# Decoder layer kernel: the squares of two norms are added in pairs on Pool before TensorE sums them

## Chip, cores, metric

One Trainium2 chip, all 8 cores. Each core computes one of the 8 sequences of the batch (2048 tokens, width 1024) with its own copy of the weights; the cores exchange nothing. The metric is the device time of the slowest core in microseconds, as the median of several runs.

## What is computed

One layer of a decoder, with a norm at its end. Cut to what matters here:

```python
def _rmsnorm(x, gain):
    xf = x.astype(jnp.float32)
    xf = xf * lax.rsqrt(jnp.mean(xf * xf, axis=-1, keepdims=True) + EPS)
    return xf.astype(x.dtype) * gain

def _swiglu(x, w_gate_up, w_down):
    a, b = jnp.split(x @ w_gate_up, 2, axis=-1)
    return (jax.nn.silu(a) * b) @ w_down

h = h + 0.5 * _swiglu(_rmsnorm(h, ffn1_norm[l]), ffn1_w_gate_up[l], ffn1_w_down[l])
h = h + _mixer(_rmsnorm(h, mix_norm[l]), ...)
h = h + 0.5 * _swiglu(_rmsnorm(h, ffn2_norm[l]), ffn2_w_gate_up[l], ffn2_w_down[l])
return _rmsnorm(h, final_norm)
```

The mixer is a gated linear recurrence (HGRN2) and a dilated attention side by side, joined by gates and an output projection. It starts from the norm of h.

## The kernel before

**Layout.** The hidden state h stands transposed in SBUF as `hT[128, 4, 8, 512]` in float32: 4 tiles of 512 tokens (index tt), and in each 8 chunks of 128 channels (index c or m). Tokens are columns, so the sum of squares over the channels of a token runs over partitions and chunks. TensorE does it: for each chunk ACT squares a tile of 128x512 into bf16 (`sq`, two buffers), and a product of the all-ones matrix `ones_bf` with it adds into PSUM bank 7. Eight such "sum products" make the sum of one token tile, and every partition holds it. Then ACT takes the logarithm (`lnv`) and the exponential with scale -0.5, which gives 1/rms in another bank, and VectorE multiplies the 8 chunks of h by it and by the gain ("apply"). This is norm_sum (L422) and norm_apply (L447). Norm 0 is ahead of the first feed-forward part, norm 1 behind it (it feeds the mixer, into `xnT`), norm 2 ahead of the second, norm 3 at the end (in place, each half of a tile's chunks is then stored by SP). In norm 3 the last token tile is cut in two halves of 256 tokens (norm_parts, L418).

**The feed-forward tails.** ffn_stream (L495) works the 22 groups of 128 hidden channels in three portions. Each has gate and up products, and down products that VectorE adds to h (`down`, L533). In the last portion, of 8 hidden groups, the down products go token tile by token tile: for tile tt and chunk m, 8 products of 128x512 (`bank<-s_actT,s_wd ... x8`), then one VectorE operation `s_hT<-bank,s_hT`. When a chunk is added, the norm behind may square it. So the last portion of down products runs beside norm 1 (the first tail, about 435 to 511 us) or norm 3 (the second tail, about 1682 us to the end). The down products rotate over four banks.

**What sets the order.** All of it is written as streams, Python generators that yield one small piece at a time. `Prog.schedule` (L182) takes at each step the stream whose next piece could start first by its model of the engines, plus the stream's bias and an extra that a piece may set:

```python
key = self.start_of(s.chunk) + s.bias + s.extra
```

The order so found is written into five fixed instruction queues, and semaphores do the waiting. The norm sums of the two tails have a bias of -700 ns: a sum product is taken ahead of a down product even if it is ready up to 0.7 us later. In the model an ACT operation of 512 columns costs 593 ns and a Pool operation of this size 1270 ns. `place` (L313) gives an SBUF address to a buffer and makes it wait for whatever used the same bytes. In the first tail the mixer's first projections (`bank<-s_xnT,s_whg`, 32 products) are woven in; behind it, on bank 7 too, comes hg_vog (L660), whose first products are `bank<-s_whg,s_xnT`.

Of the kernel before, what the change touches and what calls it, by code (L numbers as in the profile page):

```python
# [8 lines left out]
F32 = mybir.dt.float32  # L9
# [31 lines left out]
def toks(*shape):  # L41
    if len(shape) == 1:
        return [Tok() for _ in range(shape[0])]
    return [toks(*shape[1:]) for _ in range(shape[0])]
# [230 lines left out]
def build_program():  # L275
# [18 lines left out]
    with ExitStack() as st:  # L294
# [123 lines left out]
        def norm_parts(inplace):  # L418
            last = ((3, 0, 256), (3, 256, 512)) if inplace else ((3, 0, 512),)
            return ((0, 0, 512), (1, 0, 512), (2, 0, 512)) + last  # L420

        def norm_sum(tag, inplace, rbanks):  # L422
            for i, (tt, lo, hi) in enumerate(norm_parts(inplace)):
                n_ = hi - lo
                rb = rbanks[i % len(rbanks)]
                for c in range(8):
                    yield "h%s_%d_%d_%d" % (tag, c, tt, lo)
                    h_ = box["hT"]
                    costs = {"act": 593.0, "dve": 690.0, "pool": 1270.0} if tag == "0" else {"act": 0.0}
                    arrive = hT_t[c][tt].tw  # L430
                    eng = min(costs, key=lambda e: max(P.clk[e], arrive) + costs[e])
                    if eng == "act":
                        ACT(sq[c % 2][:, 0:n_], h_[:, tt, c, lo:hi], AF.Square, ht(c, tt, lo, hi), [sq_t[c % 2]], n_)
                    else:
                        TT(eng, sq[c % 2][:, 0:n_], h_[:, tt, c, lo:hi], h_[:, tt, c, lo:hi], ALU.mult, ht(c, tt, lo, hi), [sq_t[c % 2]], costs[eng])
                    yield None
                    MM(banks[7][:, 0:n_], ones_bf[:], sq[c % 2][:, 0:n_], c == 0, c == 7, [sq_t[c % 2], ones_t], [bt[7]], n_)
                    yield None
# [154 lines left out]
        def hg_proj():  # L593
# [8 lines left out]
            sog = [place("sog%d" % i, [128, 512], BF16, X0 + 12288 + i * 1024, sog_t[i]) for i in range(2)]  # L602
            rmask = place("rmask", [128, 512], BF16, X0 + 14336, rmask_t)
            dcs = [place("dcs%d" % i, [128, 8], F32, X0 + 15360 + i * 32, dcs_t[i]) for i in range(2)]
            vt = [place("v%d" % i, [128, 4, 512], BF16, X0 + 98304 + i * 4096, v_t[i]) for i in range(2)]
            ring["hg"] = (qg, kg, sog, dcs, vt, qg_t, kg_t, sog_t, dcs_t, v_t)
            P.events.add("hg_ready")
            whg_sb, whg_t = ring["whg"]
# [51 lines left out]
        def hg_vog():  # L660
# [3 lines left out]
            B = 7  # L664
            To, To_t = lnv[:], lnv_t
            yield "norm1_done"
            for tt in range(4):
                yield "xn1_%d" % tt
                if tt >= 2:
# [599 lines left out]
```

How the kernel before makes its waits and increments, by code:

```python
        def run(e, h):  # L234
            waited = {}
            for i, o in enumerate(prog.ops[e]):
                for ev in o["waits"]:
                    if ev[0] == "E":
                        sem, val, key = prog.esem[ev[1]], prog._resolve(ev), ("E", ev[1])
                    else:
                        sem, val, key = ev[1].h, ev[2], ("D", id(ev[1]))
                    if waited.get(key, 0) >= val:
                        continue
                    waited[key] = val
                    h.wait_ge(sem, val)
                if o["fn"] is None:
                    continue
                inst = o["fn"](h)
                if o["kind"] == "d":
                    inst.then_inc(o["ds"].h, 16)
                elif i in prog.needed[e]:
                    inst.then_inc(prog.esem[e], 1)
```

## Time and profile before

| what | us |
|---|---|
| median of 3 runs | 1764.04 (1762.62 to 2040.31) |
| the profiled execution, its own time | 1762.94 |
| span of its slowest core (core 3) | 1761.4 |
| spans of the 8 cores | 1756.0 to 1761.4 |
| TensorE busy in the span | 1670.6 (95%) |
| VectorE, ACT, Pool busy | 770.4, 622.7, 168.1 |

The profile shows one execution on its slowest core. The execution's own time is 1.5 us above the span; what is gained or lost in the span is taken to move it one for one. Of the three runs two agree with the profiled one (1762.62 and 1764.04) and one lies far above. The granted clock is 0.987 to 0.988 of full speed on all cores. In the traces "PE" is TensorE, "DVE" VectorE. A row of a timeline has the start and the length in us, the engine, the line of the helper that recorded the operation, what it writes and reads, and in brackets how long the engine was idle before it and who ended that.

### The profile page before, as it was taken

To read this page: it belongs to the slowest core of one execution; us is meant where nothing else is said; L and a number is where in the kernel's file an instruction comes from. 1 tells how busy PE (TensorE), PEld (TensorE's weight loads), DVE (VectorE), ACT (ScalarE), POOL (GpSimd) and SP (SyncE) were. 2 spreads that over 40 slices of the span, in tenths; PEclk is the share of its full clock that TensorE was granted. 3 is DMA by queue.
4 is the path that set the end of the run, shared out by engine and by line. 5 is a ranking of instruction groups with operands and counts; after the bars stand their busy time and mean duration, and the time that the engine had idled before them with its cause. 6 is when DMAs were issued, how large, how long until landed. Compare 5 with 4: busy or idle time off the path is not lost.

```text
span 1761.4 us, 25726 instructions; the slowest of 8 cores (1756.0 to 1761.4 us)
## 1 busy us (share of the span) xinstructions
PE 1670.6 (95%) x8556; PEld 763.5 (43%) x8556; DVE 770.4 (44%) x1249; ACT 622.7 (35%) x1042; POOL 168.1 (10%) x316
## 2 busy tenths in 40 slices
PE   5999999999979898899999999799999999999996
PEld 2444444444434444444444444344434444444444
DVE  4414223222655576664555445654542332232246
ACT  4310110111535665666575575523331011101133
POOL 3100101100003333200000000000010000000000
PEclk9999999999999999999999999899999999999999
DMA  8520427320240001032122212552032132222104
GB/s 231 78 36 13 66 37 120 60 36 13 96 126 7 13 7 19 1 55 46 34 34 39 46 31 46 144 131 36 1 54 49 25 54 36 37 42 45 23 37 156
DMA packets 29600, 95.17 MB, mean 54 GB/s; under 512 B 3232, under 2 KB 5408, under 8 KB 26912
## 3 DMA queue, kind: packets, MB, share of 16 engines
q0 software_dynamic: 23472, 65.19, 21.9%
q1 hardware_dynamic: 6000, 28.34, 4.5%
q8 instruction: 73, 1.20, 0.3%
q14 instruction: 55, 0.45, 0.1%
HBM read 133.52 MB, written 16.78 MB: 85 GB/s over the span
## 4 chain that ended last, share of the span: by engine, by line
PE 85%; ACT 5%; issue 3%; DVE 3%; DMA 2%; POOL 1%; DVEq 0%; ACTq 0%; POOLq 0%
PE bank L336 84%; DMA s_hT<-xT 1%; ACT s_fin L342 1%; ACT s_lnv L342 1%; PE bank L339 1%; ACT s_sq L342 1%; ACT s_T L342 1%; POOL s_Sb L351 1%; DVE s_tmp L345 1%; ACT L342 1%; DVE s_hT L348 0%; DVE s_xnT L348 0%; DVE s_S L348 0%; ACT s_vT L342 0%; DVE s_T L644 0%
## 5 line engine op out<-in xcount | busy, mean ns | idle before, releaser
L336 PE MATMUL bank<-s_xnT,s_wgu 128*128 128x512 bf16 x2816 | 619.2, 381 | 5.2 <-DVE s_xnT L348 4.6
L336 PEld LDWEIGHTS bank<-s_xnT,s_wgu 128*128 128x128 bf16 x2816 | 276.0, 98 | 343.1 <-issue 15.7
L342 ACT ACTIVATE s_sg<-bank 128x512 f32<-128x512 f32 x176 | 105.1, 597 | 657.6 <-PE bank L336 654.6
L345 DVE TENSOR_TENSOR s_actT<-s_sg,bank 128x512 bf16<-128x512 f32 x176 | 120.8, 687 | 456.8 <-PE bank L336 456.8
L336 PE MATMUL bank<-s_actT,s_wd 128*128 128x512 bf16 (+1 forms) x1472 | 314.9, 370 | 0.0
L336 PE MATMUL bank<-s_xnT,s_watt 128*128 128x512 bf16 x1152 | 284.1, 383 | 13.5 <-ACT s_qR L342 4.6
L348 DVE SCALAR_TENSOR_TENSOR s_hT<-bank,s_hT 128x512 f32<-128x512 f32 (+1 forms) x232 | 156.0, 673 | 198.6 <-PE bank L336 198.3
L336 PEld LDWEIGHTS bank<-s_actT,s_wd 128*128 128x128 bf16 x1472 | 142.9, 98 | 153.6 <-issue 0.7
L336 PEld LDWEIGHTS bank<-s_xnT,s_watt 128*128 128x128 bf16 x1152 | 104.9, 98 | 136.5 <-issue 30.9
L336 PE MATMUL bank<-s_xnT,s_wm 128*128 128x512 bf16 x512 | 127.3, 383 | 6.7 <-ACT s_sA L342 6.0
L345 DVE TENSOR_TENSOR s_tmp<-bank,s_bias 128x512 f32<-128x512 f32 (+1 forms) x200 | 104.5, 553 | 55.9 <-PE bank L336 40.2
L342 ACT ACTIVATE s_sq<-s_hT 128x512 bf16<-128x512 f32 (+1 forms) x120 | 71.3, 599 | 152.9 <-DVE s_hT L348 130.2
L342 ACT ACTIVATE s_pT<-s_tmp 128x512 bf16<-128x512 f32 (+1 forms) x160 | 94.0, 601 | 53.5 <-DVE s_tmp L345 53.0
L336 PE MATMUL bank<-s_xnT,s_whg 128*128 128x512 bf16 x384 | 95.1, 386 | 0.7 <-ACT s_v L342 0.4
L336 PEld LDWEIGHTS bank<-s_xnT,s_wm 128*128 128x128 bf16 x512 | 48.7, 98 | 64.0 <-issue 11.4
L336 PE MATMUL bank<-s_sq,s_ones_bf 128*128 128x512 bf16 (+1 forms) x136 | 50.6, 381 | 27.1 <-ACT s_sq L342 14.0
L348 DVE SCALAR_TENSOR_TENSOR s_xnT<-s_hT,s_vecs,bank 128x512 bf16<-128x512 f32 x96 | 66.3, 741 | 16.3 <-ACT bank L342 16.3
L360 POOL DMA_DIRECT2D s_wgu<-wgu x44 | 23.3, 530 | 490.2 <-PE bank L336 490.0
L342 ACT ACTIVATE s_sA<-bank 128x512 f32<-128x512 f32 x64 | 38.1, 595 | 74.1 <-PE bank L336 71.6
L345 DVE TENSOR_TENSOR s_acc<-s_acc,bank 128x512 f32<-128x512 f32 x64 | 54.6, 889 | 21.4 <-PE bank L336 21.2
L351 POOL TENSOR_SCALAR s_Sb<-s_S,s_dcs 128x128 bf16<-128x128 f32 x112 | 47.9, 429 | 163.0 <-DVE s_S L348 100.9
L336 PE MATMUL bank<-s_mT,s_wo 128*128 128x512 bf16 x256 | 60.4, 379 | 0.0
(87 smaller groups left out, 1163.7 us busy)
## 6 DMA issues: line engine op xcount, KB each, us to landing
s_wgu<-wgu POOLq DMA_DIRECT2D x44, 512.0 KB, 5.3
s_wd<-wd POOLq DMA_DIRECT2D x44, 256.0 KB, 10.4
s_watt<-watt POOLq DMA_DIRECT2D x36, 256.0 KB, 3.9
hsp<-s_hT SPq DMA_DIRECT2D x4, 2048.0 KB, 6.4
s_hT<-hsp SPq DMA_DIRECT2D x4, 2048.0 KB, 25.3
s_hT<-xT POOLq DMA_DIRECT2D x6, 1024.0 KB, 27.2
outT<-s_hT SPq DMA_DIRECT2D x6, 1024.0 KB, 3.9
s_whg<-whg POOLq DMA_DIRECT2D x8, 512.0 KB, 20.2
```

The costliest lines, as they stand in the source:

```text
L336: P.op("pe", lambda h: h.matmul(out, lhsT=lhsT, rhs=rhs, start=start, stop=stop, skip_group_check=skip), reads, writes, mm_ns(n))
L339: P.op("pe", lambda h: h.transpose(out, in_, ident_), reads, writes, mm_ns(128))
L342: P.op("act", lambda h: h.activation(out=out, in_=in_, func=func, **kw), reads, writes, act_ns(n), TABLES.get(func))
L345: P.op(eng, lambda h: h.tensor_tensor(out=out, in0=in0, in1=in1, op=op), reads, writes, ns)
L348: P.op("dve", lambda h: h.scalar_tensor_tensor(out=out, in0=in0, scalar=scalar, in1=in1, op0=op0, op1=op1), reads, writes, ns)
L351: P.op(eng, lambda h: h.tensor_scalar(out=out, in0=in0, scalar1=s1, scalar2=s2, op0=op0, op1=op1), reads, writes, ns)
L360: return lambda h: h.dma_start(out=out, in_=in_)
```

## The change

In the two tails (norms 1 and 3) norm_sum no longer lets TensorE sum every chunk. ACT writes the squares in float32 (`sqp`, four buffers of 512 columns, or `sqf`, eight of 256 on the same bytes), Pool adds the two of a pair of chunks into bf16 (`sqx`: the two old `sq` and two new buffers), and one sum product takes the pair. A tile has 4 sum products instead of 8. Only the last half tile of norm 3 keeps the old way, one ACT square and one sum product per chunk, now over four buffers. A new extra of 700 ns lies on the squares and sum products behind each sum product except a tile's last, so that it undoes the bias of -700. The new buffers lie where the mixer's `v` buffers are later, whose `place` is put off until norm 1 is done, and on the bytes of the first attention bias buffer.

```diff
         def norm_sum(tag, inplace, rbanks):
+            tail = tag in ("1", "3")
+            sqf, sqx, sqf_t, sqx_t = [], list(sq), toks(8), list(sq_t)
+            nf = nx = 0
...
                     h_ = box["hT"]
+                    if tail:
+                        if not sqf:
+                            sqf = [place("sqf%s_%d" % (tag, k), [128, 256], F32, X0 + 98304 + k * 1024, sqf_t[k]) for k in range(8)]
+                            sqp = [place("sqp%s_%d" % (tag, k), [128, 512], F32, X0 + 98304 + k * 2048, ()) for k in range(4)]
+                            ex_t = toks(2)
+                            sqx += [place("sqx%s_%d" % (tag, k), [128, 512], BF16, X0 + 106496 + k * 1024, ex_t[k]) for k in range(2)]
+                            sqx_t += ex_t
+                        last = tag == "3" and hi == 512 and lo
+                        if last:
+                            x = nx % 4
+                            nx += 1
+                            ACT(sqx[x][:, 0:n_], h_[:, tt, c, lo:hi], AF.Square, ht(c, tt, lo, hi), [sqx_t[x]], n_)
+                            yield None
+                        else:
+                            f = nf % 4 if n_ == 512 else nf % 8
+                            nf += 1
+                            src, src_t = (sqp[f], sqf_t[2 * f:2 * f + 2]) if n_ == 512 else (sqf[f], [sqf_t[f]])
+                            ACT(src[:, 0:n_], h_[:, tt, c, lo:hi], AF.Square, ht(c, tt, lo, hi), [src_t], n_)
+                            yield None
+                            if c % 2 == 0:
+                                half = (src, src_t)
+                                continue
+                            x = nx % 4
+                            nx += 1
+                            TT("pool", sqx[x][:, 0:n_], half[0][:, 0:n_], src[:, 0:n_], ALU.add, [half[1], src_t], [sqx_t[x]], 1270.0 * n_ / 512)
+                            yield None
+                        MM(banks[7][:, 0:n_], ones_bf[:], sqx[x][:, 0:n_], c == (0 if last else 1), c == 7, [sqx_t[x], ones_t], [bt[7]], n_)
+                        P.extra = 700.0 if c < 7 else (0.0 if last else 0.0)
+                        yield None
+                        continue
...
-            vt = [place("v%d" % i, [128, 4, 512], BF16, X0 + 98304 + i * 4096, v_t[i]) for i in range(2)]
+            vt = []
...
             yield "norm1_done"
+            vt.extend(place("v%d" % i, [128, 4, 512], BF16, X0 + 98304 + i * 4096, v_t[i]) for i in range(2))
```

How the queues change. On TensorE in the second tail, from its first down products on; `s_wd` marks down products, `s_ones_bf` sum products (`s_sq` and the two `s_sqx` are the four buffers that they read). Before:

```order
L336 MATMUL bank<-s_actT_125,s_wd_126 128x512 x16
L336 MATMUL bank<-s_sq,s_ones_bf 128x512
L336 MATMUL bank<-s_actT_125,s_wd_126 128x512 x8
L336 MATMUL bank<-s_sq,s_ones_bf 128x512
L336 MATMUL bank<-s_actT_125,s_wd_126 128x512 x8
```

Now:

```order
L336 MATMUL bank<-s_actT_139,s_wd_140 128x512 x32
L336 MATMUL bank<-s_sq,s_ones_bf 128x512
L336 MATMUL bank<-s_actT_139,s_wd_140 128x512 x16
L336 MATMUL bank<-s_sq,s_ones_bf 128x512
L336 MATMUL bank<-s_actT_139,s_wd_140 128x512 x16
L336 MATMUL bank<-s_sqx_0_153,s_ones_bf 128x512
L336 MATMUL bank<-s_actT_139,s_wd_140 128x512 x16
L336 MATMUL bank<-s_sqx_1_154,s_ones_bf 128x512
L336 MATMUL bank<-s_actT_139,s_wd_140 128x512 x24
```

A sum product stood one chunk's down products behind the chunk that it sums; now two chunks' down products lie between a pair and its sum. The first tail has the same pattern. In its last tile the last two sum products stand behind all down products, both before and now.

On TensorE at the end of the second tail, from the last sum products of the third token tile to the end of the queue, where the down products are those of the half tiles (128x256):

```order
L336 MATMUL bank<-s_sqx_0_153,s_ones_bf 128x512
L336 MATMUL bank<-s_actT_139,s_wd_140 128x256 x24
L336 MATMUL bank<-s_sqx_1_154,s_ones_bf 128x512
L336 MATMUL bank<-s_actT_139,s_wd_140 128x256 x32
L336 MATMUL bank<-s_sq,s_ones_bf 128x256
L336 MATMUL bank<-s_actT_139,s_wd_140 128x256 x8
L336 MATMUL bank<-s_sq,s_ones_bf 128x256
L336 MATMUL bank<-s_sqx_0_153,s_ones_bf 128x256
L336 MATMUL bank<-s_actT_139,s_wd_140 128x256 x8
L336 MATMUL bank<-s_sqx_1_154,s_ones_bf 128x256
L336 MATMUL bank<-s_actT_139,s_wd_140 128x256 x16
L336 MATMUL bank<-s_sq,s_ones_bf 128x256 x2
```

Then follow, one by one, the last five groups of 8 down products with the last six sum products, of which two close the queue. Before, nearly every group of 8 or 16 half-width down products had its sum product behind it.

On VectorE at the very end of the kernel; `bank,s_hT` is the adding of down products, `s_hT,s_vecs,bank` an apply. Before:

```order
L348 SCALAR_TENSOR_TENSOR s_hT_119<-s_hT_119,s_vecs,bank 128x256
L348 SCALAR_TENSOR_TENSOR s_hT_119<-bank,s_hT_119 128x256
L348 SCALAR_TENSOR_TENSOR s_hT_119<-s_hT_119,s_vecs,bank 128x256
L348 SCALAR_TENSOR_TENSOR s_hT_119<-bank,s_hT_119 128x256
L348 SCALAR_TENSOR_TENSOR s_hT_119<-s_hT_119,s_vecs,bank 128x256 x10
```

Now:

```order
L348 SCALAR_TENSOR_TENSOR s_hT_133<-s_hT_133,s_vecs,bank 128x512
L348 SCALAR_TENSOR_TENSOR s_hT_133<-bank,s_hT_133 128x256
L348 SCALAR_TENSOR_TENSOR s_hT_133<-s_hT_133,s_vecs,bank 128x512
L348 SCALAR_TENSOR_TENSOR s_hT_133<-s_hT_133,s_vecs,bank 128x256 x16
```

Behind the last add stood 10 half-width applies; now one apply of the tile before and 16 half-width ones stand there. On Pool 16 adds come in each tail, in the first tail between the two products `s_kg` of the recurrence. Between the tails, from the first `bank<-s_whg,s_xnT` products to the second tail's first down product, all five queues hold the same instructions in the same order as before.

## Rows read from the trace of the kernel before

**Rows 1.** The page: span, busy time (share, instructions), last chain by engine

```profile
span 1761.4 us, 25726 instructions; the slowest of 8 cores (1756.0 to 1761.4 us)
...
PE 1670.6 (95%) x8556; PEld 763.5 (43%) x8556; DVE 770.4 (44%) x1249; ACT 622.7 (35%) x1042; POOL 168.1 (10%) x316
...
PE 85%; ACT 5%; issue 3%; DVE 3%; DMA 2%; POOL 1%; DVEq 0%; ACTq 0%; POOLq 0%
```

**Rows 2.** TensorE's waits (total us, times, longest): first tail, second tail, its half-width part

```profile
PE bank L336 <- ACT s_sq L342: 3.1, 4, 1.3
...
PE bank L336 <- ACT s_sq L342: 5.9, 13, 1.0
...
PE bank L336 <- ACT s_sq L342: 5.3, 11, 1.0
```

**Rows 3.** Timeline, two neighbouring sum products of the first tail

```profile
444.94 0.38 PE L336 MATMUL bank<-s_sq,s_ones_bf 128*128 128x512 bf16 x1
...
446.88 0.38 PE L336 MATMUL bank<-s_sq,s_ones_bf 128*128 128x512 bf16 x1
```

**Rows 4.** Timeline, first tail: its start, and from its last down products on

```profile
435.56 0.81 PE L336 MATMUL bank<-s_actT,s_wd 128*128 128x512 bf16 x3
...
505.78 1.89 PE L336 MATMUL bank<-s_actT,s_wd 128*128 128x512 bf16 x8
...
507.78 0.69 DVE L348 SCALAR_TENSOR_TENSOR s_hT<-bank,s_hT 128x512 f32<-128x512 f32 x1 [0.60 <-PE bank L336]
...
508.67 0.63 ACT L342 ACTIVATE s_sq<-s_hT 128x512 bf16<-128x512 f32 x1 [1.02 <-DVE s_hT L348]
...
509.45 0.38 PE L336 MATMUL bank<-s_sq,s_ones_bf 128*128 128x512 bf16 x1 [1.27 <-ACT s_sq L342]
...
510.66 1.89 PE L336 MATMUL bank<-s_whg,s_xnT 128*128 128x512 bf16 x8 [0.84 <-ACT s_lnv L342]
```

**Rows 5.** Lines and timeline of Pool's two-input products, and what stands beside them

```profile
L345 POOL TENSOR_TENSOR s_kg<-s_T,s_T 128x512 bf16<-128x512 f32 x16 | 20.3, 1270 | 88.3 <-ACT s_T L342 88.1 <-POOL s_Sb L351 0.2
...
26.96 1.04 POOL L345 TENSOR_TENSOR s_sq<-s_hT 128x512 bf16<-128x512 f32 x1 [3.03 <-PE bank L336]
...
28.15 0.38 PE L336 MATMUL bank<-s_sq,s_ones_bf 128*128 128x512 bf16 x1 [0.30 <-POOL s_sq L345]
...
477.68 2.71 DVE L348 SCALAR_TENSOR_TENSOR s_xnT<-s_hT,s_vecs,bank 128x512 bf16<-128x512 f32 x4
...
484.75 1.26 POOL L345 TENSOR_TENSOR s_kg<-s_T,s_T 128x512 bf16<-128x512 f32 x1 [6.72 <-ACT s_T L342]
484.80 1.24 DVE L354 COPY s_dcs<-s_T 128x8 f32<-128x8 f32 x1
```

**Rows 6.** Timeline, second tail: a tile's last sum product, then ACT's next squares

```profile
1699.64 0.38 PE L336 MATMUL bank<-s_sq,s_ones_bf 128*128 128x512 bf16 x1
...
1702.62 1.13 ACT L342 ACTIVATE s_sq<-s_hT 128x512 bf16<-128x512 f32 x2
```

**Rows 7.** Timeline, second tail: its start, its half-width part, its last chain

```profile
1681.88 0.38 PE L336 MATMUL bank<-s_actT,s_wd 128*128 128x512 bf16 x1
...
1729.89 1.03 PE L336 MATMUL bank<-s_actT,s_wd 128*128 128x256 bf16 x8
...
1732.12 1.91 PE L336 MATMUL bank<-s_actT,s_wd 128*128 128x256 bf16 x16
...
1751.16 1.03 PE L336 MATMUL bank<-s_actT,s_wd 128*128 128x256 bf16 x8
...
1752.30 0.42 DVE L348 SCALAR_TENSOR_TENSOR s_hT<-bank,s_hT 128x256 f32<-128x256 f32 x1 [0.17 <-PE bank L336]
...
1752.93 0.42 ACT L342 ACTIVATE s_sq<-s_hT 128x256 bf16<-128x256 f32 x1 [0.57 <-DVE s_hT L348]
...
1753.49 0.27 PE L336 MATMUL bank<-s_sq,s_ones_bf 128*128 128x256 bf16 x1 [0.71 <-ACT s_sq L342]
...
1754.82 3.22 DVE L348 SCALAR_TENSOR_TENSOR s_hT<-s_hT,s_vecs,bank 128x256 f32<-128x256 f32 x8 [1.31 <-ACT bank L342]
```

## The prediction, made before the change was run

> **What bounds the kernel now.** I read the page first: TensorE is busy 1670.6 of 1761.4 us, and the chain that ended last lies on it for 85% [rows 1]. So a product that goes is worth its place in TensorE's queue, as long as nothing else ends later. Next I looked at both tails in the timeline. Between two neighbouring sum products stand 8 down products, and they start 1.94 us apart [rows 3]: nine products, 1.94 / 9 = 0.2156 us each, with no wait. The printed length of 0.38 us is that of a pipelined product and must not be added up. At half width, 16 products take 1.91 us with the last one's 0.27 in it [rows 7], so (1.91 - 0.27) / 15 = 0.109 us each. Last, TensorE's waits for squares: 3.1 us in the first tail and 5.9 in the second, of which 5.3 in the half-width part at its end [rows 2]. These waits are the second thing the change touches.
>
> How much TensorE idles in each part, from starts and counts:
> - First tail: from 435.56 to the end of issue of its last down products, 505.78 + 8 x 0.2156 = 507.50 [rows 4]: 71.94 us. In it 256 down, 32 projection and 30 sum products: 318 x 0.2156 = 68.6. Idle 3.35. Then the chain add, square, sum, logarithm, until the first product of the next stage at 510.66 [rows 4]: 3.16 us in which TensorE has only two sums.
> - Second tail, full width: 1681.88 to 1729.89 [rows 7], 48.0 us for 192 down and 23 sum products, 46.4. Idle 1.6.
> - Second tail, half width: 1729.89 to 1751.16 + 8 x 0.109 = 1752.03 [rows 7], 22.1 us for one full sum, 128 half downs and 14 half sums: 0.2 + 14.0 + 1.5 = 15.7. Idle 6.4.
> - Then 1752.30 (last add), 1754.82 (first apply of the last half) and 3.22 us of applies to 1758.04 [rows 7], and the last store.
>
> **The first tail, changed.** 16 of 32 sum products go: 16 x 0.2156 = 3.45 us. 14 of them stand ahead of the last down product, so that part has 302 products, 65.1 us. The waits: a pair's sum now has 16 down products between it and its chunk, 3.45 us, plus often another sum. The chain it waits for has these steps: end of issue to add 0.28, add to square 0.89, square to its reader 0.78 [rows 4], Pool 1.27 for two float32 inputs (16 products of that kind average 1270 ns; a square of one input took 1.04), Pool to TensorE 28.15 - 28.00 = 0.15 [rows 5]. That is 3.37 us, under 3.45: the cover just holds. Where ACT first loads its table for the logarithm, the squares of the next tile resume 2.98 us after the tile's last sum, and the second starts 1.13 - 0.63 = 0.5 later [rows 6] (a square's own length is 0.63 [rows 4]); the pair's sum could start at 2.98 + 0.5 + 0.78 + 1.27 + 0.15 = 5.68 us, and 24 down products and a sum cover 5.39. A wait of 0.3. I can't walk the stretch where ACT also works for the recurrence; its waits lie between 0.5 us (all others gone) and 4 us (as before and a little more), and I take 1.5 for the whole tail, as the nearer row, the 3.1 us of waits [rows 2], holds 1.27 us that belongs to the closing chain [rows 4], which leaves 1.8. The closing chain gets Pool in it: 3.16 before becomes 0.28 + 0.89 + 0.78 + 1.27 + 0.15 + 1.21 = 4.58, where 1.21 is 509.45 to 510.66 [rows 4]. Sum: 65.1 + 1.5 + 4.6 = 71.2, against 75.1 before. Gain 3.9 us. With the waits at 0.5 it is 4.9, at 4 it is 1.4. Between the tails nothing is moved. The loads for attention, which Pool issues behind its last add, go out 3.4 us after the last down product; their first reader stands behind the closing chain and 32 products of the next stage, at 4.6 + 6.9 = 11.5 us, so I cost them at nothing.
>
> **The second tail, full width.** 12 sums go: 203 products, 43.8 us, with the 0.3 us behind the table load and 0.5 of small gaps: 44.6. Gain 3.4 us.
>
> **The second tail, half width.** Work: 0.2 + 14.0 + 10 x 0.109 = 15.3 us. I walked the queues from the first half-width down product (u = 0), with the steps above at half width (add to square 0.63, square to sum 0.56 [rows 7], Pool 0.65 as half of 1.27, a full apply 2.71 / 4 = 0.68 [rows 5]). The third tile's last pair is squared at 0.94, added by Pool from 1.72 to 2.99 and can be summed at 3.14, while the three groups ahead end at 2.62: wait 0.5. Its logarithm and exponential hold ACT until 4.8; so the first half's third pair is late by 0.4 and its fourth, added on VectorE at 8.16, is ready at 10.1 where TensorE is at 9.2: wait 0.9. In the last half tile the single squares give waits of 0.45, 0.45, 0.05 and 0.4, where VectorE's interleaved applies hold the adds back. Together 3.2: 18.4 us against 22.1. Gain 3.7. The ends are 0.4 (only four half sums gone, all waits stay) and 6.8 (no wait left).
>
> **The end.** On VectorE 16 half applies and one full apply stand behind the last add, where 10 stood. The last half's 1/rms is there 2.52 us after the last add, as before (1752.30 to 1754.82 [rows 7]), but VectorE gets to it only after one apply of 0.68 and 8 of 3.22 / 8 = 0.40. From the last add to the last apply: 0.4 + 0.7 + 6.4 = 7.5 less their overlaps, say 7.4, against 5.74. Loss 1.7 us (between 0.9, were the full apply hidden, and 2.5, were the stores issued closely behind one another to hold up the last one). The last store itself is unchanged.
>
> **Sum.** 3.9 + 3.4 + 3.7 - 1.7 = 9.3 us. From the profiled execution's own 1762.94: 1753.6 us. The two undisturbed runs shown, 1762.62 and 1764.04, lie around the same base, so the median should come out there too.
>
> **What Pool's adds do to VectorE.** Pool has been idle in the tails but for two products. Beside one of these a small VectorE copy took 1.24 us, as long as Pool's product [rows 5]: it was held. The four applies that ran beside the other product took 2.71 us, 0.68 each [rows 5], and they are the tail's common kind, with one input in PSUM: not held. I price the adds and applies at no delay, and the two copies of the first tail at up to 1.2 us each, inside the range. The Trainium skill (GPSIMD Engine Reference, section 1, Specifications) says that VectorE contends with Pool for SBUF in a 2-port mode or with two SBUF inputs. By that rule, the copies and the two scans of the first tail can be held and the adds and applies can't; the trace agrees for the copy, and for the scans no row here shows it.
>
> **Rivals.**
> 1. Only the products go, the waits stay. Pool's latency takes the place of the squares' in each tile: tail one 65.1 + 3.35 + 4.58 = 73.0, gain 2.1; full width 2.6; half width 0.4; end -1.7. Total 3.4, so 1759.5 us. For it: the cover of 3.45 us beats the chain of 3.37 by 0.1 only. Against: for all but the last pair of a tile the extra of 700 ns puts the sum behind work that is ready. Chance 0.2.
> 2. The waits go nearly all: half width 6.8, tail one 4.9, full width 3.7, end -1.2 give 14.2, so 1748.7. For it: the walk charges VectorE and ACT each step in strict turn. Against: in the walk three of six waits come from single squares with no Pool in them, as before. Chance 0.1.
> 3. Slower: Pool's adds hold VectorE's adds and applies as the copy was held, at most 1.24 us each. A full-width pair's chain is then 3.37 + 1.24 = 4.61 us against a cover of 3.67 with the sum between: 0.94 wait for each of 28 full-width pairs, 26 us, and 1753.6 + 26 = 1780. It decides against the change from 0.3 us of spare plus 9.3 / 28 = 0.33, so from some 0.63 us of holding per pair. Against it stand the four applies of 2.71 us. Chance 0.06.
> 4. The gain of the first tail is lost in the next stage, if that is paced by something else than its start (VectorE waits there for the spill of h by DMA): then 5.4 remain, 1757.5. Against: the spill is issued behind the same applies and moves with them. Chance 0.09.
>
> The forecast has the rest, 0.55, with a range of its own of 1750.5 to 1757. The range for 8 in 10, which takes in the ends of the waits on both sides (1753.6 - 1.0 - 3.1 - 0.8 = 1748.7 and 1753.6 + 2.5 + 3.3 + 0.8 = 1760.2), is 1749 to 1760.5. A measurement of this kernel tells about 2%, or 35 us, from no change; all cases here lie inside that. Faster by more 0.02, slower by more 0.02, within 0.96.
>
> **What would show it.** Right: in the first tail the first product `bank<-s_whg,s_xnT` starts 3 to 5 us earlier, at 506 to 508; the half-width part takes 18 to 19 us; the waits of TensorE for squares fall from 9 us to about 4, now partly on Pool; the time between last add and last apply grows from 5.7 to 7.4; Pool's adds average 1.27 us and VectorE's adds stay at 0.69. Wrong: VectorE operations in the tails longer than 0.75 us beside Pool's (rival 3), waits on Pool of over 5 us (rival 1), or the middle longer than the 1171.2 us that lie between 510.66 and 1681.88 now (rival 4).

## The result, and the profile after

The changed kernel takes 1754.92 and 1756.57 us where the kernel before takes 1762.62 and 1764.04: ratio 0.9952, 95% interval 0.9929 to 0.9976, a gain of half a per cent, clear of the noise though far within 2%. In the other three of its five runs the cores of one die had a granted clock of 0.81 to 0.87 instead of 0.985, so that the plain median of the five, 1953.98, says nothing of the change, and such runs of any kernel are left out in all that follows. Eight further runs gave 1753.8 to 1755.9, with ratios of 0.9953 (0.9937 to 0.9968) and 0.9956 (0.9943 to 0.9968). The forecast was 1753.6, in 1749 to 1760.5.

The profiled execution took 1756.57 us; its page, slowest core 6, against [rows 1]:

```profile
span 1755.0 us, 25730 instructions; the slowest of 8 cores (1750.6 to 1755.0 us)
PE 1665.3 (95%) x8524; PEld 761.6 (43%) x8524; DVE 771.9 (44%) x1249; ACT 620.8 (35%) x1042; POOL 206.7 (12%) x348
PE 85%; ACT 5%; issue 3%; DVE 3%; DMA 2%; POOL 1%; DVEq 0%; POOLq 0%; ACTq 0%
```

TensorE lost 5.3 us of busy time, and the last chain still lies on it. The shares don't tell where the gain is. For that I read marks in the timeline of every core: the first down product of each tail, the first `bank<-s_whg,s_xnT`, the first half-width down product, the last add, the last apply. As in the prediction, the closing chain begins and the half-width part ends where the last down product has been issued, 0.27 to 0.28 us ahead of its add; the 0.27 us between the half-width part and the last add, the same in every kernel, stand in no row below. In these two kernels all parts but the middle and the last store repeat to 0.25 us over the cores, mostly to 0.02. Medians of the 8 cores, us:

| part | before | forecast | after |
|---|---|---|---|
| first tail (in it the closing chain) | 75.11 (3.17) | 71.2 (4.6) | 71.69 (4.63) |
| middle | 1169.8 | unchanged | 1169.6 |
| second tail, full width | 48.01 | 44.6 | 44.72 |
| second tail, half width | 22.14 | 18.4 | 18.49 |
| last add to last apply | 5.74 | 7.4 | 7.34 |
| last apply to the end of the span | 3.38 | unchanged | 4.42 |

The end of the first tail, in the timeline of core 6 (start, duration, engine, line, operation, and in brackets the idle time before it and what ended it); it answers to [rows 4]:

```profile
505.50 0.38 PE L336 MATMUL bank<-s_sqx,s_ones_bf 128*128 128x512 bf16 x1
505.77 0.69 DVE L348 SCALAR_TENSOR_TENSOR s_hT<-bank,s_hT 128x512 f32<-128x512 f32 x1 [0.38 <-PE bank L336]
506.61 0.63 ACT L342 ACTIVATE s_sqp<-s_hT 128x512 f32<-128x512 f32 x1 [1.04 <-DVE s_hT L348]
507.50 1.26 POOL L345 TENSOR_TENSOR s_sqx<-s_sqp,s_sqp 128x512 bf16<-128x512 f32 x1 [2.40 <-ACT s_sqp L342]
508.91 0.38 PE L336 MATMUL bank<-s_sqx,s_ones_bf 128*128 128x512 bf16 x1 [3.03 <-POOL s_sqx L345]
509.38 0.60 ACT L342 ACTIVATE s_lnv<-bank 128x512 f32<-128x512 f32 x1 [2.14 <-PE bank L336]
510.12 1.19 PE L336 MATMUL bank<-s_whg,s_xnT 128*128 128x512 bf16 x3 [0.84 <-ACT s_lnv L342]
```

Add, square, Pool's sum, product, logarithm: 505.77 to 510.12, and 0.28 us ahead of it for the last down products to reach VectorE, is the closing chain with Pool in it, 4.63 us. The tail begins later on this core (438.43), so that 510.12 is 71.69 us after its start.

TensorE's waits in the first tail (engine, tile, who it waited for: us, times, longest), which answer to the first row of [rows 2]:

```profile
PE bank L336 <- POOL s_sqx L345: 3.8, 2, 3.0
PE bank L336 <- ACT s_lnv L342: 0.8, 1, 0.8
PE bank L336 <- POOL s_sq L345: 0.3, 1, 0.3
PE bank L336 <- DVE s_qg L345: 0.3, 1, 0.3
```

3.0 of the 3.8 are the closing chain; the products before it wait for Pool 1.1 us where they waited 1.8 us for ACT (3.1 less 1.27 in the closing chain [rows 4]). The same for the second tail, where the longest, 1.1, is the last sum of all:

```profile
PE bank L336 <- ACT s_sqx L342: 1.4, 2, 1.1
PE bank L336 <- POOL s_sqx L345: 1.3, 3, 0.7
PE bank L336 <- POOL s_sq L345: 0.6, 1, 0.6
PE bank L336 <- ACT s_sq L342: 0.5, 2, 0.3
```

The half-width part, the other place of [rows 2], in TensorE's timeline:

```profile
1724.69 2.78 PE L336 MATMUL bank<-s_actT,s_wd 128*128 128x256 bf16 x24
1727.89 0.38 PE L336 MATMUL bank<-s_sqx,s_ones_bf 128*128 128x512 bf16 x1 [0.42 <-POOL s_sqx L345]
1728.10 3.65 PE L336 MATMUL bank<-s_actT,s_wd 128*128 128x256 bf16 x32
1733.06 0.27 PE L336 MATMUL bank<-s_sqx,s_ones_bf 128*128 128x256 bf16 x1 [0.21 <-POOL s_sqx L345]
1734.92 0.27 PE L336 MATMUL bank<-s_sqx,s_ones_bf 128*128 128x256 bf16 x1 [0.70 <-POOL s_sqx L345]
```

These are the three waits on Pool that the walk had put at 0.5, 0.4 and 0.9. The brackets count from the printed end of the product before; with 0.109 us for each product issued, as in the walk, the gaps are 0.6, 0.4 and 0.9 (1727.89 - 1724.69 - 24 x 0.109 = 0.58 for the first). And the end, against [rows 7]:

```profile
1743.45 0.42 DVE L348 SCALAR_TENSOR_TENSOR s_hT<-bank,s_hT 128x256 f32<-128x256 f32 x1 [0.34 <-PE bank L336]
1743.79 7.00 DVE L348 SCALAR_TENSOR_TENSOR s_hT<-s_hT,s_vecs,bank 128x512 f32<-128x512 f32 x17
1744.61 6.64 SPq L360 DMA_DIRECT2D outT<-s_hT  x5
1744.64 0.27 PE L336 MATMUL bank<-s_sqx,s_ones_bf 128*128 128x256 bf16 x1 [1.14 <-ACT s_sqx L342]
1745.54 0.39 ACT L342 ACTIVATE bank<-s_lnv 128x256 f32<-128x256 f32 x1
```

VectorE's 17 applies run in one piece (the row has the shape of its first, the full-width one; 16 half-width ones follow). The last 1/rms is ready at about 1745.9, long before VectorE comes to it: VectorE bounds the end now, not the closing chain. The windows behind it (window, its length, busy us and count on PE, PEld, DVE, ACT, POOL, granted clock, DMA share, GB/s), first after, then before:

```profile
1745.00:1747.00 2.00, 0.00 (x0) 0.00 (x0) 2.00 (x6) 0.77 (x2) 0.00 (x0) 0.76 0.80 328
1747.00:1749.00 2.00, 0.00 (x0) 0.00 (x0) 2.00 (x6) 0.00 (x0) 0.00 (x0) 0.50 1.00 356
1749.00:1751.00 2.00, 0.00 (x0) 0.00 (x0) 1.79 (x5) 0.00 (x0) 0.00 (x0) 0.50 1.03 343
1751.00:1753.00 2.00, 0.00 (x0) 0.00 (x0) 0.00 (x0) 0.00 (x0) 0.00 (x0) 0.50 1.03 337
```

```profile
1755.00:1757.00 2.00, 0.00 (x0) 0.00 (x0) 2.00 (x6) 0.00 (x0) 0.00 (x0) 0.68 0.51 177
1757.00:1759.00 2.00, 0.00 (x0) 0.00 (x0) 1.04 (x3) 0.00 (x0) 0.00 (x0) 0.50 0.76 254
1759.00:1761.00 2.00, 0.00 (x0) 0.00 (x0) 0.00 (x0) 0.00 (x0) 0.00 (x0) 0.50 0.80 270
```

After, the DMA engines are busy throughout (share 1.00 to 1.03) while the stores of the bunched applies go out. A half-width store lands 3.9 to 4.3 us after its issue on this core, where it took 3.0 to 3.1 before.

The description of the change ahead of the prediction has one thing wrong: the extra of 700 ns lies on the sum product itself (each but a tile's last), so the product is what comes later; it doesn't lie on the squares behind it.

### The profile page after: what moved, and what is told of

The parts are those of the page before. It is cut to its first block, busy times and chain, and to the rows that moved or that the text cites. A ratio compares the mean times of both kernels' runs of the same rounds, so it can differ in the third digit from the quotient of the medians.

```text
span 1755.0 us, 25730 instructions; the slowest of 8 cores (1750.6 to 1755.0 us)
## 1 busy us (share of the span) xinstructions
PE 1665.3 (95%) x8524; PEld 761.6 (43%) x8524; DVE 771.9 (44%) x1249; ACT 620.8 (35%) x1042; POOL 206.7 (12%) x348
## 4 chain that ended last, share of the span: by engine, by line
PE 85%; ACT 5%; issue 3%; DVE 3%; DMA 2%; POOL 1%; DVEq 0%; POOLq 0%; ACTq 0%
PE bank L336 84%; DMA s_hT<-xT 1%; ACT s_fin L342 1%; PE bank L339 1%; DVE s_hT L348 1%; DVE s_tmp L345 1%; ACT s_vT L342 1%; ACT s_T L342 1%; POOL s_Sb L351 1%; ACT s_lnv L342 1%; ACT L342 0%; DMA s_wgu<-wgu 0%; DVE s_T L677 0%; DMA s_wm<-wmA 0%; DVE s_S L348 0%
## 5 line engine op out<-in xcount | busy, mean ns | idle before, releaser
L336 PE MATMUL bank<-s_actT,s_wd 128*128 128x512 bf16 (+1 forms) x1472 | 310.9, 370 | 0.0
L336 PEld LDWEIGHTS bank<-s_xnT,s_wm 128*128 128x128 bf16 x512 | 48.8, 99 | 63.5 <-issue 11.1
L342 ACT ACTIVATE s_sq<-s_hT 128x512 bf16<-128x512 f32 (+1 forms) x52 | 31.5, 611 | 76.4 <-DVE s_hT L348 57.8
L360 POOL DMA_DIRECT2D s_wd<-wd x44 | 23.3, 554 | 276.2 <-PE bank L336 275.5
```

What stands on the lines that cost most here:

```text
L336: P.op("pe", lambda h: h.matmul(out, lhsT=lhsT, rhs=rhs, start=start, stop=stop, skip_group_check=skip), reads, writes, mm_ns(n))
L342: P.op("act", lambda h: h.activation(out=out, in_=in_, func=func, **kw), reads, writes, act_ns(n), TABLES.get(func))
L360: return lambda h: h.dma_start(out=out, in_=in_)
```

## The experiments

What each left, medians of the 8 cores in us. "Parts" is the sum of the five parts less that of before (154.4); "cores" is the mean over all cores and runs less that of before on the same chip (1760.0 and 1759.7; for "after, first" that of the chip which ran beside the first four). What lies between the two is the middle and the start. That is up to 3 us, as much as some of the effects, so the readings below rest on the parts.

| kernel | first tail (closing) | full | half | to last apply | last store | parts | cores |
|---|---|---|---|---|---|---|---|
| after, first | 71.69 (4.63) | 44.72 | 18.49 | 7.34 | 4.42 | -7.7 | -7.5 |
| e1_late_single | 74.23 (3.17) | 46.78 | 19.65 | 5.74 | 3.35 | -4.6 | -7.4 |
| f2_pairs_no_delay | 73.90 (4.74) | 45.85 | 22.14 | 5.74 | 3.38 | -3.4 | -4.5 |
| p2_pool_twice | 84.33 (6.18) | 51.85 | 22.46 | 7.35 | 4.25 | +15.8 | +14.3 |
| g1_applies_early | 71.69 (4.63) | 49.19 | 22.06 | 5.75 | 3.38 | -2.3 | -1.9 |
| after_again | 71.68 (4.63) | 44.73 | 18.49 | 7.34 | 4.23 | -7.9 | -8.8 |
| k1_last_pairs_single | 70.15 (3.10) | 44.43 | 18.50 | 6.69 | 3.81 | -10.8 | -12.8 |
| n2_last_pairs_single_all_tiles | 70.15 (3.10) | 44.65 | 19.68 | 5.74 | 3.37 | -10.8 | -12.3 |
| n3_applies_700 | 70.16 (3.10) | 44.44 | 18.81 | 5.74 | 3.38 | -11.9 | -13.8 |
| n3_again | 70.16 (3.10) | 44.43 | 18.82 | 5.74 | 3.40 | -11.8 | -14.1 |
| after_third | 71.69 (4.63) | 44.72 | 18.50 | 7.34 | 4.33 | -7.8 | -7.5 |

**One half of the change: late products, single squares, four buffers.**

```diff
-                        last = tag == "3" and hi == 512 and lo
+                        last = True
```

> One half of the change: the sum products keep the 700 ns of lateness and have four bf16 buffers, but each square has its own sum product again (64 in all) and Pool adds nothing. Theory (the products that go and the waits that go are two separate gains; the lateness alone takes most of the waits): the first tail takes 75.11 us minus most of its 3.1 us of waits, 72.5 to 73.5, with a closing chain of 3.2 as before; the second tail's full-width part 47 to 48 (4 of its waits were none to begin with); its half-width part 18.6 to 19.6 (4 more half products than after, 0.44 us, and no Pool in the chain); last add to last apply 7.3, last apply to the end of the span 4.4 as in the changed kernel. Total 3 to 5 us under before, so half of the gain. Rival (the waits come from ACT's and VectorE's pace of squares, and only fewer products per tile take them away): first tail 75, full-width 48, half-width 22, end longer: total level with before or up to 2.6 us above it.

Ratio 0.9961 (0.9944 to 0.9979). The first tail, 74.23, is over my range, the full-width part, 46.78, a little under it, the half-width part, 19.65, at its edge. The end misses: it did not grow at all, since here only 12 half-width applies stand behind the last add (4 and then 8, in VectorE's timeline) and not 17. TensorE's waits for the squares, first tail, then second:

```profile
PE bank L336 <- ACT s_sq L342: 1.3, 1, 1.3
PE bank L336 <- DVE s_dcs L354: 0.6, 1, 0.6
...
PE bank L336 <- ACT s_sqx L342: 2.3, 5, 0.7
PE bank L336 <- ACT s_sq L342: 0.4, 2, 0.2
```

The first tail's 1.3 is the closing chain alone; in the second 2.7 are left of 5.9 [rows 2]. In the first tail a new wait of 0.6 us for VectorE's `s_dcs` takes part of it back. So without a single pair most of the waits for squares go, and 0.9, 1.2 and 2.5 us of the three parts. The rival, that only fewer products could, is out. But this version keeps the two new buffers as well as the lateness. Before, with two buffers, ACT had to wait for TensorE to give one back in the second tail (0.7 us, once, in the first); with four it never does:

```profile
ACT s_sq L342 <- PE bank L336: 4.8, 7, 1.6
```

What lateness and buffers do apart was not tested, and "lateness" below stands for both where a version is compared with before. What the pairs add to them (this run against the changed kernel) and what the lateness adds to pairs and buffers (the next run) is free of this. The whole time doesn't show what the parts show: in the mean of the cores this kernel is level with the changed one (-7.4 against -7.5), because its middle is 3 us shorter (1166.4), of which more below.

**The other half: pairs without lateness.**

```diff
-                        P.extra = 700.0 if c < 7 else (0.0 if last else 0.0)
+                        P.extra = 0.0
```

> The other half: Pool adds the squares in pairs, with no lateness for the sum products. Theory (the lateness is what covers Pool's latency): the instructions' order differs from the changed kernel's in a dozen places on TensorE, mostly in the second tail's half-width part, so the cost shows there: TensorE waits for s_sq and s_sqx of 5 to 7 us in the half-width part instead of about 3.3, which then takes 20 to 22 us instead of 18.5; first tail 72 to 73 instead of 71.7; full-width part 44.7 to 45.5; end 6 to 7.3. Total 2 to 4 us above the changed kernel. Rival (the planner places the products late enough by itself): every part within 0.5 us of the changed kernel, total within 1.

Ratio 0.9991 (0.9981 to 1.0002): pairs, with the four buffers, bring 1.2 us in the first tail, 2.2 at full width and nothing at half width (22.14, where the waits on squares and Pool stayed). In the mean of the cores it is 3.0 us above the changed kernel, as expected, but the parts are not as expected: the first tail, the full-width and the half-width part lie 0.1 to 0.9 us above my ranges and the end, with 13 applies behind the last add, below its own. At full width of the second tail the two halves add up, 1.2 + 2.2 against 3.3 together. In the first tail they bring more together, 3.4, than apart, 0.9 + 1.2, and in the half-width part too, 3.65 against 2.5 + 0.0: there Pool's sum without lateness costs what the missing products give.

**Pool's work doubled.** The line of Pool's addition stands twice, with a planner's cost of 0 for the second.

```diff
                             TT("pool", sqx[x][:, 0:n_], half[0][:, 0:n_], src[:, 0:n_], ALU.add, [half[1], src_t], [sqx_t[x]], 1270.0 * n_ / 512)
+                            TT("pool", sqx[x][:, 0:n_], half[0][:, 0:n_], src[:, 0:n_], ALU.add, [half[1], src_t], [sqx_t[x]], 0.0)
```

> The changed kernel with each of Pool's 32 additions done twice in a row (the same sum written twice), the planner's cost for the second being nothing, so that the order stays but for three places. It measures the spare time behind Pool. Theory (my walk: the cover of a pair's sum is 3.45 us of down products and the chain 3.37, so nearly nothing is spare; further sums between help by 0.2): each of the 28 full-width pairs waits about 1.0 to 1.2 us more, so TensorE's waits on Pool grow by 28 to 33 us, though a wait also moves everything behind it and then the next chunk's chain starts from a later add by the same amount, so there is no way to win it back: first tail 71.7 to 84 or 87, full-width part 44.7 to 56 or 58, half-width 18.5 to 21, total 25 to 35 us above the changed kernel. Rival (the lateness puts the sum another 8 down products later for most pairs, with 1.3 us or more spare): first tail grows by the closing chain's 1.27 and under 2 us more, full-width part by under 2, total 3 to 6 us above.

Ratio 1.0095 (1.0075 to 1.0115). In the mean of the cores it is 21.8 us above the changed kernel, between the two expectations. In the first tail:

```profile
PE bank L336 <- POOL s_sqx L345: 8.8, 5, 4.3
PE bank L336 <- POOL s_sq L345: 4.1, 3, 2.2
```

The longest, 4.3, is the closing chain. Less that chain's 1.55, the first tail grew by 11.1 us over 15 pairs, 0.74 each (the cores differ here, 81.9 to 85.2 us for the tail); the full-width part grew by 7.1 over 12 pairs, 0.59 each. Of the 1.27 us added to each, 0.5 to 0.7 was covered in the mean: that is the spare time behind Pool at full width, where I had 0.1 to 0.3. It is very unequal: on the core shown eight of the 16 sums of the first tail did not wait at all, and one waited 2.2 us. At half width nearly all of it showed: 4.0 us for one full and four half additions (1.27 + 4 x 0.72 = 4.2 at most).

**The applies of the last norm without lateness.**

```diff
-                    P.extra = 900.0 if tag != "0" and hi < 512 or tt < 3 and tag != "0" else 0.0
+                    P.extra = 0.0 if tag in ("0", "3") else 900.0 if tt < 3 else 0.0
```

> The changed kernel, but in the last norm VectorE's applies have no lateness of their own (900 ns before), so that they come in blocks of 8 between the adds, and 8 half-width applies stand behind the last add where 16 half and one full stood. TensorE's order shifts in some ten places. Theory (the loss at the end, 1.6 us on VectorE and 1.04 in the last store, is due to the applies that were pushed behind the last add, and to their stores that leave closely one behind another and fill the DMA queues): last add to last apply 5.0 to 5.8 us instead of 7.34, last apply to end of span 3.4 to 3.7 instead of 4.42; the landing of the last half-width stores 3.0 to 3.3 us again. Against it the blocks of 8 applies (5.4 us) hold back the adds behind them, and with them the squares and the banks: full-width and half-width part together 1 to 4 us longer. Total between 1.5 under and 2.5 above the changed kernel. Rival for the store (it ends with the number of half stores or with their size, not with how closely they are issued): the last store stays at 4.4 though the applies have come apart.

Ratio 0.9997 (0.9986 to 1.0008). End and last store are back at 5.75 and 3.38, as the theory has it; the rival, by which the last store goes with the number or size of the half stores, is out. But the full-width and half-width parts lost 8.0 us, twice my bound. VectorE's timeline shows why:

```profile
1718.18 5.36 DVE L348 SCALAR_TENSOR_TENSOR s_hT<-s_hT,s_vecs,bank 128x512 f32<-128x512 f32 x8 [2.17 <-ACT bank L342]
1723.46 2.48 DVE L348 SCALAR_TENSOR_TENSOR s_hT<-bank,s_hT 128x512 f32<-128x512 f32 x4
```

VectorE waits 2.17 us for a 1/rms and then runs 8 applies before the next add; four adds that had long been ready follow in a row, and the squares and sums of their chunks come late. The lateness of the applies, there before the change, is what keeps them from this.

**The changed kernel again, and three versions with fewer pairs.** `k1` takes back the pairs that I held to be losses; `n2` also the third tile's last; `n3` is `k1` with 700 ns for the applies. In `k1` the first diff below, or the same condition otherwise written, stands alone; in `n3` both.

```diff
-                        last = tag == "3" and hi == 512 and lo
+                        last = tag == "1" and tt == 3 and c > 5 or tag == "3" and tt == 3
-                        MM(banks[7][:, 0:n_], ones_bf[:], sqx[x][:, 0:n_], c == (0 if last else 1), c == 7, [sqx_t[x], ones_t], [bt[7]], n_)
+                        MM(banks[7][:, 0:n_], ones_bf[:], sqx[x][:, 0:n_], c == (0 if last and tag == "3" else 1), c == 7, [sqx_t[x], ones_t], [bt[7]], n_)
```

```diff
-                    P.extra = 900.0 if tag != "0" and hi < 512 or tt < 3 and tag != "0" else 0.0
+                    P.extra = 0.0 if tag == "0" else (700.0 if tt < 3 or hi < 512 else 0.0) if tag == "3" else 900.0 if tt < 3 else 0.0
```

In `n2` the first diff's condition is `tag == "1" and tt == 3 and c > 5 or tag == "3" and (tt == 3 or tt == 2 and c > 5)`, the product starts where `tt == 3 and tag == "3"`, and the second diff is absent.

> The changed kernel once more, unaltered, as the base for the runs beside it and for the middle between the tails. If the tails are fixed by the program, their parts repeat to 0.1 us: 71.7, 44.7, 18.5, 7.34 and 4.3 to 4.5 us. If the middle's length is set by the granted clock and not by the program, it is not 1169.6 again but anywhere from 1166 to 1171 with a clock to match, the closing chain of 4.63 us included: in that case the 1166 to 1167 seen with the single squares, with the pairs without lateness and with Pool's work doubled say nothing of those edits. If on the contrary these edits shorten the middle, it is 1169 to 1170 again. Total against before: 0.995 to 0.997.

> Pairs only where they pay by my reckoning: the first tail's last pair (chunks 6 and 7 of the fourth tile) and the whole half-width part of the second tail go back to single squares; everything else as changed. Theory: the first tail's closing chain loses Pool's step and gets one product and one square back, 4.63 to 3.2 or 3.3, the part before it grows by 0.2, first tail 70.4 to 70.6 instead of 71.69. Full-width part as changed, 44.7. Half-width part 19.3 to 19.7 as with single squares throughout (19.65), though 16 half-width applies stand behind the last add (17 with a full one in the changed kernel), so that last add to last apply takes 6.5 to 6.8 instead of 7.34; the last store 3.4 to 4.0. Total 1 to 2 us under the changed kernel. Rival (the closing chain is hidden in the next stage): the first tail as said, but the middle longer by as much.

> As the run before it, and also the last pair of the second tail's third tile single. By the order VectorE then has a half-width apply between each of the last five adds and 13 half-width applies behind the last. Theory of the end (the number of applies behind the last add sets it, once more than what the closing chain hides): last add to last apply 5.7 and last store 3.4, as with the single squares throughout and with the pairs without lateness; half-width part 19.3 to 20; full-width 44.7 to 45; first tail 70.5. Half-width part, end and store together 28.5 to 29 instead of 30.25. Total 2.5 to 3.5 us under the changed kernel. Rival (VectorE bounds the half-width part: half an add of 0.42 and a full apply of 0.74 for each 1.3 us, so an apply taken out of the end reappears in the part before it): half-width part 20.5 to 21 and the sum 30 again.

> As the one with the single last pairs, but the lateness of the last norm's applies is 700 ns instead of 900, so that by the order they begin one place earlier: 12 half-width applies behind the last add and four between the last adds, TensorE's order the same but for a few places. Same theory: first tail 70.5, full-width 44.7, half-width 19.3 to 19.8, last add to last apply 5.74, last store 3.4, total 2.7 to 3.5 us under the changed kernel; this is the version that should beat both. Rival (as with lateness 0, an earlier apply holds back an add): full-width part 45.5 or more, half-width 21 or more, total level with the changed kernel or above.

The parts of the changed kernel repeated. The first tail's last pair was a loss of 1.5 us, a little more than expected: the closing chain is 3.10, and the part before it did not grow. The rival, that this would be lost again in the next stage, is out: the middle did not grow in any of the three (1167.7, 1167.4 and 1165.9). The half-width part of `k1` is as fast with single squares (18.50) as with pairs (18.49): four more half products, 0.44 us, against fewer waits on Pool. Behind the last add stand 17 applies in the changed kernel, 16 in `k1`, 13 in `n2`, 12 in `n3`; last add to last apply took 7.34, 6.69, 5.74, 5.74. Half-width part, end and store of `n2` are 28.8 us, as its theory has it, so its rival, that VectorE would give the time back there, is out; but its parts sum to no less than those of `k1`. The rival of `n3` is out too (44.44 and 18.81). In `n3`:

```profile
1737.37 0.42 DVE L348 SCALAR_TENSOR_TENSOR s_hT<-bank,s_hT 128x256 f32<-128x256 f32 x1
1737.71 1.65 DVE L348 SCALAR_TENSOR_TENSOR s_hT<-s_hT,s_vecs,bank 128x256 f32<-128x256 f32 x4
...
1739.89 3.22 DVE L348 SCALAR_TENSOR_TENSOR s_hT<-s_hT,s_vecs,bank 128x256 f32<-128x256 f32 x8 [0.53 <-ACT bank L342]
```

The closing chain of 2.52 us and the last half's own 8 applies (3.22) are the floor, 5.74. Into the 2.52 go the four applies that `n3` has besides, and the five of `n2`; the changed kernel has a full one and eight half ones there, and the rest of them stands behind the chain. The last store goes with it: 4.2 to 4.4, 3.81, 3.37, 3.38. In `n2` the 13 half-width applies run in one piece as in the changed kernel, 0.4 us apart, and the store is short all the same, so the spacing alone doesn't lengthen it: there the last full-width apply starts 5.1 us ahead of them, in the changed kernel it is the first of the bunch.

**`n3` and the changed kernel once more.**

> The version with the single last pairs and 700 ns for the last norm's applies, once more, beside the changed kernel. Its parts repeat: 70.16, 44.44, 18.81, 5.74 and 3.4 us. If the parts between the marks are all that it gains, it is 4 us under the changed kernel and 12 under before in the mean of the cores. If the shorter middle seen with it (1165.9 against 1169) is the program's, it is 5 to 7 under the changed kernel again; if it was that execution's clock, the middle is 1168 to 1170 this time and the difference 4.

> The changed kernel a third time, for the comparison: 71.7, 44.7, 18.5, 7.34 and 4.2 to 4.4 us, middle 1169 to 1170 if its length is the program's; ratio to before 0.995 to 0.9965.

`n3` has ratios to before of 0.9939 (0.9925 to 0.9952) and 0.9934 (0.9921 to 0.9948). Its ten runs gave 1748.7 to 1753.9, median 1752.6, the changed kernel's ten 1753.8 to 1756.6, median 1755.6. So `n3` beats both kernels, the changed one by some 3 us on the slowest core and 4.0 in the parts. In the mean of the cores it is 6.6 us, as its middle is shorter again (1165.9 and 1166.5, against 1169.1 to 1170.2 in the changed kernel). By what I had written down before the run, 5 to 7 us, that is the program's and not one execution's clock. The granted clock plays a part from core to core:

```profile
core 4: 1743.5 us, clock 0.990
core 5: 1742.9 us, clock 0.989
core 6: 1751.2 us, clock 0.986
```

These are three cores of `n3_again`, all with the same parts to 0.03 us. On core 6 the middle took 1170.9, on core 5 1165.8. But it doesn't explain the difference between the kernels: summed over the clock records inside the middle, TensorE stood at the lower of its two levels (1.2 GHz) for 32.0 us in `n3_again` and for 31.6 us in the changed kernel beside it, in the mean of the cores, and the middles took 1167.4 and 1170.0 in the same mean. The larger part of the difference, 1.8 us (2.4 in the run before), lies in the first 218 us, up to the last products with `s_whg`. Medians of 1166.4 and 1167.0 stand in e1 and f2 too, 1167.4 to 1168.2 in k1, n2 and p2, and 1169.1 to 1170.2 in before, g1 and the three runs of the changed kernel. The closing chain's length doesn't sort them (p2 has the longest), and TensorE's order between the tails is the same. The cause stays open; the 4.0 us in the parts are what is shown for `n3`.

## Where the prediction held, and the step that failed

- **Sum.** Forecast gain 9.3 us; the parts give 7.7 to 7.9, the median of the runs 7.6. The mechanism was the forecast's, and every part but one came within 0.5 us. Of the 1.6 us that are missing, 1.0 is the last store, 0.5 the waits of the first tail.
- **The step that failed** is the term of the end: "The last store itself is unchanged." It was put at nothing with no row for it, and took 1.04 us more (4.42 against 3.38, and 4.2 to 4.3 in the later runs). More under "The end" below.
- **First tail.** Forecast 71.2, measured 71.69. Products and closing chain (4.58 against 4.63) hold. The waits, taken at 1.5 for the tail, a part of which I couldn't walk, were 1.96: ahead of the closing chain the tail took 71.69 - 4.63 = 67.06, for work of 65.1.
- **Full width.** 44.6 against 44.72. **Half width.** 18.4 against 18.49, with the walk's three waits on Pool at their places. In the last half tile the walk had waits of 0.45, 0.45, 0.05 and 0.4 for single squares; counted from issue there were three, 0.43, 0.43 and 0.41 (0.25 to 0.27 in the brackets).
- **The waits as a sign.** I had TensorE's waits fall from 9 us to about 4, and over 5 us on Pool as a sign of rival 1. They fell from 9.0 only to 7.9, and 6.0 of them are on Pool. The sign was badly set, as it left out that the closing chain would wait on Pool too: that is 3.0 of the 6.0. Without the two closing waits the fall is from 7.0 to 3.8, and the lengths of the parts, which rival 1 had at 73.0, 45.4 and 21.7, decide for the forecast.
- **The cover.** "3.37 us, under 3.45: the cover just holds" was right in sign and too strict: doubling Pool shows 0.5 to 0.7 us of spare per full-width pair in the mean. The walk took 16 down products between every pair and its sum; what gives the rest was not taken apart. The break-even of rival 3, which I put at 0.63 us of holding per pair, was therefore farther off.
- **The end.** VectorE's part, 7.4 against 7.34, holds. The last store is where it failed. I had the mechanism as the bound of 2.5 us (stores closely behind one another) and gave it no share. A half-width store is 4 x 128 x 256 x 4 bytes = 0.52 MB, 1.54 us at the 340 GB/s of the windows; a bunch of applies issues one every 4 x 0.40 = 1.6 us, so by this estimate what a full-width store of twice the size leaves in the queue at its start is hardly worked off. With 12 or 13 applies behind the last add the last store took 3.4, with 16 3.8, with 17, the first of them full-width, 4.2 to 4.4. That the bunch lengthens the last store is shown by these runs and by the one with early applies; that it does so through a backlog of the full-width stores fits `n2` and is not tested apart.
- **Rival 1** (only the products go) gave a gain of 3.4; pairs without lateness are that case, and their parts give 3.4. That the sums agree is in part luck: the rival had 2.1, 2.6, 0.4 and -1.7 for the tails' three parts and the end, the run 1.2, 2.2, 0.0 and 0.0. What keeps the change out of it is the lateness, so this rival was rightly the nearest.
- **Rival 2** did not come: the waits at half width stay, 3.1 us counted from issue, 1.8 of them on Pool.
- **Rival 3** did not come. VectorE's adds took 690 ns as before, its applies 739. **Rival 4** did not: the middle is 1169.6 against 1169.8.

VectorE beside Pool in the first tail, groups by line (count, then busy us and mean ns), first after, then before:

```profile
L348 DVE SCALAR_TENSOR_TENSOR s_hT<-bank,s_hT 128x512 f32<-128x512 f32 x32 | 22.0, 690 | 21.0 <-PE bank L336 20.9
L348 DVE SCALAR_TENSOR_TENSOR s_xnT<-s_hT,s_vecs,bank 128x512 bf16<-128x512 f32 x25 | 17.8, 739 | 3.6 <-ACT bank L342 3.6
L677 DVE TENSOR_TENSOR_SCAN s_T<-s_rmask,s_T 128x512 f32<-128x512 bf16 x2 | 2.8, 1412 | 0.0
L354 DVE COPY s_dcs<-s_T 128x8 f32<-128x8 f32 x2 | 2.5, 1243 | 0.0
```

```profile
L644 DVE TENSOR_TENSOR_SCAN s_T<-s_rmask,s_T 128x512 f32<-128x512 bf16 x2 | 2.4, 1224 | 0.5 <-ACT s_T L342 0.5
L354 DVE COPY s_dcs<-s_T 128x8 f32<-128x8 f32 x2 | 1.4, 702 | 0.0
```

## What to carry to other kernels

A longer way to a result (here Pool between ACT and TensorE) pays only where enough other work lies between, and the last one of each stage has none: give that one the short way, as `n3` does (1.5 us for the first tail's last pair; for the last pair of the second tail's third tile, in `n2`, the parts show no gain). Before work is made late, see what is behind the last point where it could hide; here up to five half-width applies besides the last tile's own cost nothing there, further ones cost nearly their full time, and then their stores do too. And two edits that hide each other's cost have to be measured apart and together: neither pairs nor lateness alone shows what both bring. A buffer added on the way belongs to the count of edits.

## What the runs showed of the hardware

Two of VectorE's operations were held by Pool's. The small copy took 1243 ns both times. Both copies now begin 0.05 us behind one of Pool's products (`s_kg`) and end with it; before, one did so [rows 5], while the other began 0.01 us ahead of Pool's and took 0.16 us. And one of the two scans, beside an addition that the change put there, took 1.61 instead of 1.22 us:

```profile
486.41 1.28 POOL L345 TENSOR_TENSOR s_sq<-s_sqp,s_sqp 128x512 bf16<-128x512 f32 x1 [4.55 <-ACT s_sqp L342]
...
487.15 1.61 DVE L677 TENSOR_TENSOR_SCAN s_T<-s_rmask,s_T 128x512 f32<-128x512 bf16 x1
```

The scan lost 0.39 of the 0.54 us that Pool was still at work; this is so on all eight cores, and the tail's other scan, with Pool idle, took 1.21 to 1.22. The adds and applies with one input in PSUM were not touched. The prediction cited the Trainium skill (GPSIMD Engine Reference, section 1, Specifications) that VectorE contends with Pool where both its inputs are in SBUF, and had no row for the scan: this one agrees. Both together cost VectorE 1.5 us, of which at most the 0.3 us that TensorE waits for `s_qg` reached the path.

A half-width addition on Pool took 0.72 us, not the half of 1.27. And in the windows of 2 us above, this kernel's stores moved 337 to 356 GB/s at a DMA share of 1.0. An end paced by VectorE, at 0.40 us for each half-width apply, issues 0.52 MB each 1.6 us, or 328 GB/s, which by this estimate is nearly all of it.
